# Norm-boundary work spread over the work groups of a phase, in a two-layer hybrid decoder step on eight cores

## The chip, the cores and the metric

The kernel runs on all 8 cores of one Trainium2 chip, each with one of the eight prompt sequences and 16 of the 128 sample rows; no core talks to another. The metric is device time in microseconds of the slowest core.

## What is computed

Two decoder layers are applied to activations of width 1024, for 2048 prompt tokens and 16 sample tokens per core. In each layer every sub-layer stands between two RMS norms, and its output is added to the residual x:

```
x = x + 0.5 * rms_norm(swiglu(rms_norm(x, f1_pre), ...), f1_post)      # FFN 1, inner width 2816
x = x + rms_norm(concat(y_a, y_b, y_c) @ w_out, m_post)                # mixer, from rms_norm(x, m_pre) @ w_in
x = x + 0.5 * rms_norm(swiglu(rms_norm(x, f2_pre), ...), f2_post)      # FFN 2
x = x + rms_norm(sigmoid(rms_norm(x, e_pre) @ e_wg) * (p @ e_wp), e_post)   # per-layer embedding
```

The mixer has three parts: a gated convolution of 3 taps, a spatial mix inside chunks of 128 tokens, and a convolution of 31 taps with a layer norm. Inputs and outputs are float32; the kernel multiplies in bfloat16.

So between two sub-layers there is always a boundary: the post-norm of what was computed, the addition to x, and the pre-norm of the next sub-layer.

## The kernel before

**Tiles and subs.** The tokens of a core are worked in two tiles of 1024, the first with the 16 sample tokens beside it. A tile is cut into subs, the moving columns of a matmul: tile 0 has three, of 400, 384 and 256 columns; tile 1 has two of 512. Activations lie transposed in SBUF: features on partitions (8 blocks of 128, so KC is 8), tokens in the free dimension. The subs form two streams: stream 0 is sub 0, stream 1 the rest.

**Names.** XT holds the residual x in float32. R1 (shown as R) holds H, the normed bfloat16 input of a sub-layer, and in its place later YSB, the sub-layer's output. HIDR holds the hidden values. RING is four slots for weights. PS is the eight PSUM banks: four for products, which rotate, and four for statistics. SCR is six scratch tiles that rotate. SQS holds squares for the statistics of an output.

**Order.** The program is written as one list of operations per engine, in the order in which the Python code calls the helpers, and each engine works its list in order. Line 361 is every matmul, 369 every activation, 372 every tensor_tensor, 375 every scalar_tensor_tensor, 379 every tensor_scalar, 393 every DMA. A semaphore wait stands before an operation where its operands come from another engine.

**Phases.** Each of the four matmul stages of a layer that touch a norm boundary goes through `run_phase` (L643): up (11 weight blocks, two output chunks j in each), down (8 blocks, one output chunk m of 22 matmuls in each), inA of the mixer (2 blocks), out (2 blocks, four chunks of 8 matmuls in each) and the per-layer embedding, `ple_work` (2 blocks, four chunks of 8 + 2 matmuls in each). A call of `work(p, si, slot, sn)` is a work unit: one weight block on one sub. `run_phase` cuts the blocks into a head (H), a middle (M) and a tail (T); where head and tail together are all blocks, they are one (HT). In the middle each block goes over all subs. In a head or a tail all its blocks go over stream 0 first, and then over stream 1, so that the boundary of one stream can be worked beside the matmuls of the other.

**A boundary** is the class `Bnd`. `partA` is a generator: its first step writes Ln and Exp on ScalarE (the inverse root of the mean square, `rstd_inplace`), for all subs of its stream; each further step takes one block m of one sub: a scalar_tensor_tensor on VectorE into SCR, an add into XT on GpSimd, and, where a sub-layer follows, a Square of the new x on ScalarE into H. So stream 0 needs 9 steps; stream 1 needs 17 in tile 0 and 9 in tile 1. `partB` then writes, for each sub, eight column-sum matmuls (PS<-R,ONESB), Ln and Exp, and eight scalar_tensor_tensors that make the next H.

**Where the steps stand.** In a tail, the generator of stream 0 is created after the first work unit of stream 1, and three steps are taken after this and after each later unit of stream 1; what is left is taken before `partB`. The generator of stream 1 is left pending. In the next head three of its steps are taken after each work unit of stream 0, and `resolve_pending` takes the rest and calls `partB`. `step(gen, k)` (L548) takes k steps. `YStats.add` writes a Square into SQS for each output chunk; its matmul (PS<-SQS,ONESB) is written one chunk later.

**Weights.** `wrelease` at the end of a block writes the next weight DMA into GpSimd's list.

Of the kernel before, what the change touches and what calls it, by code (L numbers as in the profile page):

```python
# [15 lines left out]
KC = 8  # L16
# [227 lines left out]
def build_program():  # L244
# [197 lines left out]
    def wload(l, key):  # L442
        i = wst["cursor"]
        assert WSEQ[i] == (l, key), (WSEQ[i], l, key)
        assert i < wst["next"]
        wst["cursor"] += 1
        sl = i % NSLOT
        return RING[sl], f"RING{sl}", i
# [41 lines left out]
    for ti, subs in enumerate(TILES):  # L490
# [37 lines left out]
        streams = [list(range(nsub)), []] if ONE_STREAM else [[0], list(range(1, nsub))]  # L528
# [20 lines left out]
        def step(gen, k):  # L549
            if gen is None:  # L550
                return
            for _ in range(k):
                try:
                    next(gen)
                except StopIteration:
                    return

        def resolve_pending():
            if pend["partB"] is not None:
                step(pend["gen"], 10 ** 6)  # L560
                pend["partB"]()
                pend["gen"] = pend["partB"] = None
# [77 lines left out]
                    rstd_inplace(st2, st2n, n)  # L640
                    h_apply_sub(self.nxt[0], self.nxt[1], si, st2, st2n)

        def run_phase(l, keys, work, head=0, tail=0, ys=None, mk_bnd=None):  # L643
            nk = len(keys)
            if head + tail >= nk:
                blocks = [("HT", list(range(nk)))]
            else:
                blocks = []
                if head:
                    blocks.append(("H", list(range(head))))  # L650
                blocks.append(("M", list(range(head, nk - tail))))
                if tail:
                    blocks.append(("T", list(range(nk - tail, nk))))
            for kind, idxs in blocks:
                if kind == "M":
                    for p in idxs:
                        slot, sn, wi = wload(l, keys[p])
                        for stm in streams:
                            for si in stm:
                                work(p, si, slot, sn)  # L660
                        wrelease(wi)
                    continue
                is_head = "H" in kind
                is_tail = ("T" in kind) and (mk_bnd is not None)
                loaded = [(p,) + wload(l, keys[p]) for p in idxs]
                for (p, slot, sn, wi) in loaded:
                    for si in streams[0]:
                        work(p, si, slot, sn)
                        if is_head:
                            step(pend["gen"], 3)  # L670
                if is_head:
                    resolve_pending()
                genA = None
                bA = mk_bnd(streams[0], ys[0]) if is_tail else None
                for (p, slot, sn, wi) in loaded:
                    for si in streams[1]:
                        work(p, si, slot, sn)
                        if is_tail:
                            if genA is None:
                                ys[0].flush()  # L680
                                genA = bA.partA()
                            step(genA, 3)
                if is_tail:
                    if genA is None:
                        ys[0].flush()
                        genA = bA.partA()
                    step(genA, 10 ** 6)
                    bA.partB()
                    ys[1].flush()
                    bB = mk_bnd(streams[1], ys[1])  # L690
                    pend["gen"] = bB.partA()
                    pend["partB"] = bB.partB
                for (p, slot, sn, wi) in loaded:
                    wrelease(wi)

        def ffn(l, f, gains_post, nxt):
            def up_work(jj, si, slot, sn):
                c0, n = subs[si][0], subs[si][1]
                wv = slot[:, 0:4096].rearrange("p (a k c) -> p a k c", a=2, k=KC)
                for jl in range(2):  # L700
                    j = 2 * jj + jl
                    gp, gpn = bank("mm")
                    up, upn = bank("mm")
                    for k in range(KC):
                        MM(gp[:, 0:n], wv[:, 0, k, jl * 128:(jl + 1) * 128], Hs(si, k), k == 0, k == KC - 1,
                           r=[sn, f"H.{si}.{k}"], w=[gpn])
                    for k in range(KC):
                        MM(up[:, 0:n], wv[:, 1, k, jl * 128:(jl + 1) * 128], Hs(si, k), k == 0, k == KC - 1,
                           r=[sn, f"H.{si}.{k}"], w=[upn])
                    t, tn = scr()  # L710
                    ACT(t[:, 0:n], gp[:, 0:n], AF.Silu, r=[gpn], w=[tn])
                    TT_(HDs(si, j), t[:, 0:n], up[:, 0:n], ALU.mult, r=[tn, upn], w=[f"HID.{si}.{j}"])

            run_phase(l, [(f"f{f}u", jj) for jj in range(11)], up_work, head=2, tail=0)
            mark(f"t{ti}l{l}.f{f}down")
            if f == 1:
                for ch in range(2):
                    for k in range(3):
                        TS(DIAGA[:, ch, k, :], IDENT, vec(l, V_ACW + ch * 3 + k), None, ALU.mult, None,
                           r=["CST", "VEC"], w=[f"DIAGA.{ch}"])  # L720
                    for k in range(31):
                        TS(DIAGC[:, ch, k, :], IDENT, vec(l, V_CCW + ch * 31 + k), None, ALU.mult, None,
                           r=["CST", "VEC"], w=[f"DIAGC.{ch}"])
            S.transfer(Hn, YSBn)
            ys = (YStats(streams[0]), YStats(streams[1]))

            def down_work(m, si, slot, sn):
                c0, n = subs[si][0], subs[si][1]
                wv = slot[:, 0:2816].rearrange("p (j c) -> p j c", j=JC)
                yp, ypn = bank("mm")  # L730
                for j in range(JC):
                    MM(yp[:, 0:n], wv[:, j, :], HDs(si, j), j == 0, j == JC - 1,
                       r=[sn, f"HID.{si}.{j}"], w=[ypn])
                ACT(Ys(si, m), yp[:, 0:n], AF.Copy, r=[ypn], w=[f"YSB.{si}.{m}"])
                ys[0 if si in streams[0] else 1].add(si, yp[:, 0:n], [ypn], n)

            run_phase(l, [(f"f{f}d", m) for m in range(KC)], down_work, head=0, tail=2, ys=ys,
                      mk_bnd=lambda sis, y: Bnd(sis, gains_post, Ys, "YSB", y, nxt))

        prenorm_first(0, G_F1PRE)  # L740

        for l in range(L):
# [71 lines left out]
            def a_work(ch, si, slot, sn):  # L814
# [16 lines left out]
                    TT_(CASN[:, l, ch, :], av[:, npr:n], pc[:, npr:n], ALU.mult, r=[avn, pcn], w=[f"CASN.{l}"])  # L831
                ACT(HDs(si, 12 + ch), pb[:, 0:n], AF.Copy, r=[pbn], w=[f"AB.{si}.{ch}"])
                defer(lambda ch=ch, si=si: conv_a(ch, si))

            run_phase(l, [("inA", 0), ("inA", 1)], a_work, head=2, tail=0)
            defer(None)

# [190 lines left out]
            def out_work(hh, si, slot, sn, ys=ys):  # L1028
                c0, n, t0_, npr, nsa = subs[si]
                wv = slot[:, 0:4096].rearrange("p (k c) -> p k c", k=KC)  # L1030
                for ml in range(4):
                    m = 4 * hh + ml
                    yp, ypn = bank("mm")
                    for k in range(KC):
                        MM(yp[:, 0:n], wv[:, k, ml * 128:(ml + 1) * 128], HDs(si, k), k == 0, k == KC - 1,
                           r=[sn, f"MIX.{si}.{k}"], w=[ypn])
                    ACT(Ys(si, m), yp[:, 0:n], AF.Copy, r=[ypn], w=[f"YSB.{si}.{m}"])
                    ys[0 if si in streams[0] else 1].add(si, yp[:, 0:n], [ypn], n)

            gm = vec(l, G_MPOST, 8)  # L1040
            run_phase(l, [("out", 0), ("out", 1)], out_work, head=0, tail=2, ys=ys,
                      mk_bnd=lambda sis, y, gm=gm, l=l: Bnd(sis, gm, Ys, "YSB", y, (l, G_F2PRE)))
            S.transfer(MIXERn, HIDn)

# [9 lines left out]
            def ple_work(hh, si, slot, sn, ys=ys, wp=wp, psn=psn):  # L1054
# [3 lines left out]
                for ml in range(4):  # L1058
# [6 lines left out]
                    for k in range(2):  # L1065
# [3 lines left out]
                    ACT(t[:, 0:n], gp[:, 0:n], AF.Sigmoid, r=[gpn], w=[tn])  # L1069
                    TT_(Ys2(si, m), t[:, 0:n], pp[:, 0:n], ALU.mult, r=[tn, ppn], w=[f"YSB2.{si}.{m}"])  # L1070
                    ys[0 if si in streams[0] else 1].add(si, Ys2(si, m), [f"YSB2.{si}.{m}"], n)

            nxt = (l + 1, G_F1PRE) if l + 1 < L else None
            ge = vec(l, G_EPOST, 8)
            run_phase(l, [("ewg", 0), ("ewg", 1)], ple_work, head=2, tail=2, ys=ys,
                      mk_bnd=lambda sis, y, ge=ge, nxt=nxt: Bnd(sis, ge, Ys2, "YSB2", y, nxt))
            wrelease(wiP)
            S.transfer(YSB2n, HIDn)
# [75 lines left out]
```

How the kernel before makes its waits and increments, by code:

```python
    def emit(self, name, eng, sems, final_waits=()):  # L222
        waited = {}
        for op in self.ops[name]:
            need = {}
            for d in op.deps:
                key = d.chan if d.chan is not None else d.eng
                if d.val > need.get(key, 0):
                    need[key] = d.val
            for key, v in need.items():
                if waited.get(key, 0) < v:
                    eng.wait_ge(sems[key], v)
                    waited[key] = v
            ins = op.fn(eng)
            if op.chan is not None:
                ins.then_inc(sems[op.chan], 16)
            elif op.signal:
                ins.then_inc(sems[op.eng], 1)
        for key in final_waits:
            if self.chan_cnt.get(key, 0) > 0:
                eng.wait_ge(sems[key], self.chan_cnt[key])
```

## Time and profile before

| | |
|---|---|
| runs shown | 3442.58, 3446.38 and 3711.83 us, median 3446.38 us |
| profiled execution | 3443.01 us; span of its slowest core 3441.5 us |
| spans of the eight cores | 3428.0 to 3441.5 us |
| granted TensorE clock, mean of the slowest core | 0.899 |
| TensorE matmul busy | 2854.7 us, 83% of the span |
| VectorE, ScalarE, GpSimd busy | 28%, 30%, 15% |
| chain that ended last | TensorE 68%, ScalarE 8%, issue 7%, GpSimd 6%, VectorE 6%, DMA 3% |

Times in rows are microseconds from the start of the span. In a row of the timeline stand the start, the length, the engine (PE TensorE's matmuls, ACT ScalarE, DVE VectorE, POOL GpSimd), the line, the operation, written tile <- read tiles, the shape of one, the number of them merged in the row, and in brackets the idle time of the engine just before it with what ended it. Statistics' Ln and Exp are the ACTIVATE rows SCR<-PS and PS<-SCR; a Silu or Sigmoid is SCR<-PS too; the Square of x is R<-XT; the add into x is XT<-XT,SCR. ACT_TABLE_LOAD switches ScalarE's function set. The granted clock is 1 at 2.4 GHz and 0.5 at 1.2 GHz.

### The profile page before, as it was taken

How to read it: one execution, taken by the hardware profiler on the slowest of the kernel's cores; microseconds unless marked ns; L12 is line 12 of the kernel's file. 1: busy time of each engine (PE TensorE's matmuls, PEld its weight loads, DVE VectorE, ACT ScalarE, POOL GpSimd, SP SyncE). 2: the span in 40 equal slices, each digit the busy share in tenths (PEclk: the TensorE clock that was granted, in tenths of full speed). 3: DMA queues.
4: the chain of work that ended last, by engine and by line, in shares of the span. 5: the costliest groups of instructions: out<-in, count | busy, mean ns of one | idle time of the engine just before them, and what ended most of it. 6: DMA issues, size and time to landing. Idle time of an engine off the chain costs nothing.

```text
span 3441.5 us, 44955 instructions; the slowest of 8 cores (3428.0 to 3441.5 us)
## 1 busy us (share of the span) xinstructions
PE 2854.7 (83%) x15028; PEld 1479.9 (43%) x15028; DVE 976.4 (28%) x2235; ACT 1048.2 (30%) x1927; POOL 518.2 (15%) x932
## 2 busy tenths in 40 slices
PE   3998778997699777899639987889967997879984
PEld 1664444663366444466314433334422442324431
DVE  2232523203323261320322325131033123422113
ACT  2123253124412325312431132521243113351133
POOL 0002311002200221100220013110022002220013
PEclk9998898998799889899869998989977998979996
DMA  5433212331243320233153342123313333213321
GB/s 121 77 62 68 51 26 51 73 61 36 38 80 62 65 51 16 50 74 61 36 135 69 62 76 50 23 56 71 61 25 62 70 69 54 52 25 74 63 48 49
DMA packets 43249, 202.29 MB, mean 59 GB/s; under 512 B 9072, under 2 KB 12944, under 8 KB 28144
## 3 DMA queue, kind: packets, MB, share of 16 engines
q0 software_dynamic: 29824, 178.29, 28.6%
q1 hardware_dynamic: 13200, 21.13, 1.9%
q8 instruction: 126, 2.06, 0.2%
q14 instruction: 99, 0.81, 0.1%
HBM read 369.02 MB, written 9.63 MB: 110 GB/s over the span
## 4 chain that ended last, share of the span: by engine, by line
PE 68%; ACT 8%; issue 7%; POOL 6%; DVE 6%; DMA 3%; POOLq 0%; DVEq 0%; ACTq 0%; SPq 0%
PE PS L361 68%; POOL XT L372 4%; DVE SCR L375 3%; ACT L369 3%; ACT SCR L369 2%; DMA XT<-xT 1%; ACT SQS L369 1%; POOL T L372 1%; ACT PS L369 1%; ACT R L369 1%; DVE HIDR L372 1%; DMA PT<-pT 1%; DVE R L375 1%; POOL T L381 1%; POOL RS L372 1%
## 5 line engine op out<-in xcount | busy, mean ns | idle before, releaser
L361 PE MATMUL PS<-R,RING 128*128 128x512 bf16 (+3 forms) x8800 | 1686.6, 350 | 85.0 <-DVE R L375 72.2
L361 PEld LDWEIGHTS PS<-R,RING 128*128 128x128 bf16 x8800 | 878.3, 100 | 876.7 <-issue 251.8
L361 PE MATMUL PS<-HIDR,RING 128*128 128x400 bf16 (+3 forms) x4160 | 776.3, 343 | 0.0
L369 ACT ACTIVATE SCR<-PS 128x512 f32<-128x512 f32 (+3 forms) x688 | 355.6, 518 | 1148.2 <-PE PS L361 1110.1
L372 DVE TENSOR_TENSOR HIDR<-SCR,PS 128x512 bf16<-128x512 f32 (+7 forms) x560 | 326.0, 584 | 1192.8 <-PE PS L361 1035.0
L361 PEld LDWEIGHTS PS<-HIDR,RING 128*128 128x128 bf16 x4160 | 411.8, 99 | 329.6 <-issue 18.2
L372 POOL TENSOR_TENSOR XT<-XT,SCR 128x512 f32<-128x512 f32 (+3 forms) x320 | 326.6, 1054 | 851.1 <-DVE SCR L375 730.4
L393 POOL DMA_DIRECT2D RING<-W x192 | 103.2, 538 | 1940.9 <-PE PS L361 1938.6
L361 PE MATMUL PS<-SQS,ONESB 128*128 128x512 bf16 (+3 forms) x360 | 131.4, 376 | 227.0 <-ACT SQS L369 226.4
L369 ACT ACTIVATE R<-PS 128x512 f32<-128x512 f32 (+3 forms) x240 | 123.0, 513 | 522.8 <-PE PS L361 522.8
L375 DVE SCALAR_TENSOR_TENSOR R<-XT,VECT,PS 128x512 bf16<-128x512 f32 (+3 forms) x320 | 180.5, 638 | 313.2 <-ACT PS L369 289.1
L361 PE MATMUL PS<-R,ONESB 128*128 128x512 bf16 (+3 forms) x280 | 111.2, 436 | 169.0 <-ACT R L369 151.5
L375 DVE SCALAR_TENSOR_TENSOR SCR<-R,VECH,PS 128x512 f32<-128x512 f32 (+3 forms) x160 | 92.7, 639 | 532.3 <-ACT PS L369 525.3
L369 ACT ACTIVATE R<-XT 128x512 bf16<-128x512 f32 (+3 forms) x280 | 152.5, 548 | 197.6 <-POOL XT L372 196.7
L369 ACT ACT_TABLE_LOAD x107 | 137.3, 1283 | 206.8 <-PE PS L361 134.4
L361 PEld LDWEIGHTS PS<-SQS,ONESB 128*128 128x128 bf16 x360 | 36.2, 101 | 284.4 <-issue 265.7
L361 PEld LDWEIGHTS PS<-R,ONESB 128*128 128x128 bf16 x280 | 28.4, 102 | 249.0 <-issue 243.6
L369 ACT ACTIVATE SQS<-PS 128x512 bf16<-128x512 f32 (+3 forms) x240 | 122.4, 510 | 0.0
L361 PE MATMUL PS<-HIDR,DIAGC 128*128 128x384 bf16 (+2 forms) x620 | 116.9, 351 | 4.3 <-DVE HIDR L372 4.3
L361 PEld LDWEIGHTS PS<-HIDR,DIAGC 128*128 128x128 bf16 x620 | 61.8, 101 | 56.3 <-issue 13.8
L379 DVE TENSOR_SCALAR DIAGC<-CST,VECT 128x128 bf16<-128x128 f32 x248 | 71.0, 286 | 26.7 <-DVE DIAGC L379 1.3
L375 DVE SCALAR_TENSOR_TENSOR SCR<-R,VECT,PS 128x512 f32<-128x512 f32 (+3 forms) x80 | 46.3, 638 | 111.7 <-ACT PS L369 108.3
(75 smaller groups left out, 790.6 us busy)
## 6 DMA issues: line engine op xcount, KB each, us to landing
RING<-W POOLq DMA_DIRECT2D x116, 1024.0 KB, 7.7
RING<-W POOLq DMA_DIRECT2D x64, 704.0 KB, 5.9
RING<-W POOLq DMA_DIRECT2D x8, 768.0 KB, 6.3
XT<-xT SPq DMA_DIRECT2D x1, 4096.0 KB, 13.9
yT<-XT SPq DMA_DIRECT2D x1, 4096.0 KB, 11.6
XT<-xT SPq DMA_DIRECT2D x1, 2560.0 KB, 16.4
yT<-XT SPq DMA_DIRECT2D x1, 2560.0 KB, 14.6
RING<-W POOLq DMA_DIRECT2D x4, 512.0 KB, 4.9
```

What stands on the lines that cost most here:

```text
L361: S.add("pe", lambda e: e.matmul(out, lhsT, rhs, start=start, stop=stop), r=r, w=w)
L369: S.add("act", lambda e: e.activation(out=out, in_=in_, func=func, **kw), r=r, w=w)
L372: S.add(eng, lambda e: e.tensor_tensor(out=out, in0=in0, in1=in1, op=op), r=r, w=w)
L375: S.add("dve", lambda e: e.scalar_tensor_tensor(out=out, in0=in0, scalar=scalar, in1=in1, op0=op0, op1=op1), r=r, w=w)
L379: S.add(eng, lambda e: e.tensor_scalar(out=out, in0=in0, scalar1=s1, scalar2=None, op0=op0), r=r, w=w)
L381: S.add(eng, lambda e: e.tensor_scalar(out=out, in0=in0, scalar1=s1, scalar2=s2, op0=op0, op1=op1), r=r, w=w)
L393: S.add(q, lambda e: e.dma_start(out=out, in_=in_), r=r, w=w, chan=chan)
```

## The change

The steps are no longer taken between work units by `run_phase` but by a function `tick()`, which the work functions call at the end of each chunk (up: each j; down: the one m; inA: the unit; out and per-layer embedding: each m, four in a unit). How many steps a tick takes is worked out from the number of steps and of ticks: the parameter `gpc` is the number of ticks in a unit. In a head the ticks begin with the first unit of stream 0. In a tail the generator is created before the second unit of stream 1 rather than after the first, and its first steps are taken at that unit's first tick.

```diff
+        tick_state = {"gen": None, "per": 0}
+        def tick():
+            if tick_state["gen"] is not None:
+                step(tick_state["gen"], tick_state["per"])
+        def gen_steps(sis):
+            return 1 + KC * len(sis)
...
+                if is_head and pend["gen"] is not None:
+                    ngrp = max(1, len(loaded) * len(streams[0]) * gpc)
+                    tick_state["gen"] = pend["gen"]
+                    tick_state["per"] = -(-gen_steps(streams[1]) // ngrp)
                 for (p, slot, sn, wi) in loaded:
                     for si in streams[0]:
                         work(p, si, slot, sn)
-                        if is_head:
-                            step(pend["gen"], 3)
+                tick_state["gen"] = None
                 if is_head:
                     resolve_pending()
                 genA = None
                 bA = mk_bnd(streams[0], ys[0]) if is_tail else None
+                first = True
                 for (p, slot, sn, wi) in loaded:
                     for si in streams[1]:
+                        if is_tail and not first and genA is None:
+                            ys[0].flush()
+                            genA = bA.partA()
+                            ngrp = max(1, len(loaded) * len(streams[1]) * gpc - gpc)
+                            tick_state["gen"] = genA
+                            tick_state["per"] = -(-gen_steps(streams[0]) // ngrp)
                         work(p, si, slot, sn)
-                        if is_tail:
-                            if genA is None:
-                                ys[0].flush()
-                                genA = bA.partA()
-                            step(genA, 3)
+                        first = False
+                tick_state["gen"] = None
```

`tick()` stands at the end of the loop body over j in `up_work` (gpc=2), at the end of `down_work` and of `a_work` (gpc=1), and at the end of the loop body over m in `out_work` and `ple_work` (gpc=4).

Steps per tick that follow from it, with the number of ticks in which they can be taken:

| | tile 0 before | tile 0 after | tile 1 before | tile 1 after |
|---|---|---|---|---|
| up head | 3, 3, rest 11 | 5 at each of 4 | 3, 3, rest 3 | 3 at each of 4 |
| inA head | 3, 3, rest 11 | 9 at each of 2 | 3, 3, rest 3 | 5 at each of 2 |
| embedding head | 3, 3, rest 11 | 3 at each of 8 | 3, 3, rest 3 | 2 at each of 8 |
| down tail | 3 after units 1 to 3 of 4 | 3 after units 2 to 4 | 3, 3, rest 3 | 9 after unit 2 of 2 |
| out and embedding tail | 3 after units 1 to 3 of 4 | 1 at each of 12 | 3, 3, rest 3 | 3 at each of 4 |

## Rows read from the trace of the kernel before

**Rows 1.** TensorE's waits: line, waited for, total us, times, longest us

```profile
PE PS L361 <- ACT SQS L369: 226.4, 67, 51.5
PE PS L361 <- ACT R L369: 151.5, 178, 5.6
```

**Rows 2.** Timeline, end of a down phase of tile 1

```profile
2030.69 4.91 PE L361 MATMUL PS<-HIDR,RING 128*128 128x512 bf16 x22
...
2031.63 1.28 ACT L369 ACT_TABLE_LOAD   x1
...
2035.33 9.83 POOL L372 TENSOR_TENSOR XT<-XT,SCR 128x512 f32<-128x512 f32 x8 [18.73 <-DVE SCR L375]
...
2046.77 0.60 ACT L369 ACTIVATE SCR<-PS 128x512 f32<-128x512 f32 x1 [0.82 <-PE PS L361]
```

**Rows 3.** Timeline, end of a down phase of tile 0

```profile
297.34 2.56 PE L361 MATMUL PS<-HIDR,RING 128*128 128x256 bf16 x22
...
298.21 1.28 ACT L369 ACT_TABLE_LOAD   x1
...
310.83 0.50 ACT L369 ACTIVATE SCR<-PS 128x400 f32<-128x400 f32 x1
```

**Rows 4.** Timeline, start of an up phase of tile 1

```profile
2245.30 0.60 ACT L369 ACTIVATE SCR<-PS 128x512 f32<-128x512 f32 x1
...
2249.44 1.28 ACT L369 ACT_TABLE_LOAD   x1
...
2253.16 2.49 POOL L372 TENSOR_TENSOR XT<-XT,SCR 128x512 f32<-128x512 f32 x2 [21.23 <-DVE SCR L375]
...
2260.66 7.38 POOL L372 TENSOR_TENSOR XT<-XT,SCR 128x512 f32<-128x512 f32 x6 [5.01 <-DVE SCR L375]
...
2269.62 1.28 ACT L369 ACT_TABLE_LOAD   x1 [0.81 <-PE PS L361]
```

**Rows 5.** Timeline, start of an up phase of tile 0

```profile
534.27 0.50 ACT L369 ACTIVATE SCR<-PS 128x400 f32<-128x400 f32 x1
...
538.04 1.28 ACT L369 ACT_TABLE_LOAD   x1
...
541.40 1.95 POOL L372 TENSOR_TENSOR XT<-XT,SCR 128x384 f32<-128x384 f32 x2 [15.70 <-DVE SCR L375]
...
547.79 11.22 POOL L372 TENSOR_TENSOR XT<-XT,SCR 128x384 f32<-128x384 f32 x14 [4.44 <-DVE SCR L375]
...
559.60 1.28 ACT L369 ACT_TABLE_LOAD   x1
```

**Rows 6.** Timeline, end of an out phase of tile 1

```profile
2216.32 1.28 ACT L369 ACT_TABLE_LOAD   x1
...
2217.34 1.89 PE L361 MATMUL PS<-HIDR,RING 128*128 128x512 bf16 x8
...
2231.92 3.84 ACT L369 ACTIVATE R<-XT 128x512 bf16<-128x512 f32 x6
...
2236.38 0.60 ACT L369 ACTIVATE SCR<-PS 128x512 f32<-128x512 f32 x1 [0.62 <-PE PS L361]
```

**Rows 7.** Timeline, TensorE at the end of an out phase of tile 0

```profile
503.14 1.03 PE L361 MATMUL PS<-HIDR,RING 128*128 128x256 bf16 x8
...
509.69 0.37 PE L361 MATMUL PS<-SQS,ONESB 128*128 128x256 bf16 x1 [5.52 <-ACT SQS L369]
509.86 1.91 PE L361 MATMUL PS<-HIDR,RING 128*128 128x256 bf16 x8
```

**Rows 8.** Busy time by stretch: PE, PEld, DVE, ACT, POOL (count), granted clock, DMA share, GB/s

```profile
503.10:504.30 1.20, 1.07 (x9) 0.68 (x7) 0.00 (x0) 1.19 (x2) 0.00 (x0) 1.00 0.00 0
509.70:511.80 2.10, 2.10 (x11) 1.44 (x12) 0.07 (x1) 0.29 (x2) 2.10 (x3) 0.50 0.00 0
```

**Rows 9.** Timeline, embedding phase of tile 1: a square of the head, the table load behind it

```profile
2516.67 0.63 ACT L369 ACTIVATE SQS<-HIDR 128x512 bf16<-128x512 f32 x1 [0.95 <-DVE HIDR L372]
...
2553.30 1.28 ACT L369 ACT_TABLE_LOAD   x1 [0.81 <-PE PS L361]
```

More of the change, by code:

```diff
@@ L641, in partB, with run_phase @@
                     h_apply_sub(self.nxt[0], self.nxt[1], si, st2, st2n)
-        def run_phase(l, keys, work, head=0, tail=0, ys=None, mk_bnd=None):
+        def run_phase(l, keys, work, head=0, tail=0, ys=None, mk_bnd=None, gpc=1):
             nk = len(keys)
@@ L712, in up_work @@
                     TT_(HDs(si, j), t[:, 0:n], up[:, 0:n], ALU.mult, r=[tn, upn], w=[f"HID.{si}.{j}"])
-            run_phase(l, [(f"f{f}u", jj) for jj in range(11)], up_work, head=2, tail=0)
+                    tick()
+            run_phase(l, [(f"f{f}u", jj) for jj in range(11)], up_work, head=2, tail=0, gpc=2)
             mark(f"t{ti}l{l}.f{f}down")
@@ L735, in down_work @@
                 ys[0 if si in streams[0] else 1].add(si, yp[:, 0:n], [ypn], n)
+                tick()
             run_phase(l, [(f"f{f}d", m) for m in range(KC)], down_work, head=0, tail=2, ys=ys,
@@ L833, in a_work @@
                 defer(lambda ch=ch, si=si: conv_a(ch, si))
+                tick()
             run_phase(l, [("inA", 0), ("inA", 1)], a_work, head=2, tail=0)
@@ L1038, in out_work @@
                     ys[0 if si in streams[0] else 1].add(si, yp[:, 0:n], [ypn], n)
+                    tick()
             gm = vec(l, G_MPOST, 8)
-            run_phase(l, [("out", 0), ("out", 1)], out_work, head=0, tail=2, ys=ys,
+            run_phase(l, [("out", 0), ("out", 1)], out_work, head=0, tail=2, ys=ys, gpc=4,
                       mk_bnd=lambda sis, y, gm=gm, l=l: Bnd(sis, gm, Ys, "YSB", y, (l, G_F2PRE)))
@@ L1071, in ple_work @@
                     ys[0 if si in streams[0] else 1].add(si, Ys2(si, m), [f"YSB2.{si}.{m}"], n)
+                    tick()
             nxt = (l + 1, G_F1PRE) if l + 1 < L else None
             ge = vec(l, G_EPOST, 8)
-            run_phase(l, [("ewg", 0), ("ewg", 1)], ple_work, head=2, tail=2, ys=ys,
+            run_phase(l, [("ewg", 0), ("ewg", 1)], ple_work, head=2, tail=2, ys=ys, gpc=4,
                       mk_bnd=lambda sis, y, ge=ge, nxt=nxt: Bnd(sis, ge, Ys2, "YSB2", y, nxt))
```

## Prediction, made before the changed kernel was built

> **What bounds the kernel now.** I read the list of TensorE's waits first. The long totals are waits for ScalarE: 226.4 us for squares in SQS (51.5 of them once, at the start) and 151.5 us for squares in R [rows 1]. Those squares belong to the norm boundaries that the generators write out. Then I read the timeline at each kind of boundary. The reader is to see the same chain everywhere: ScalarE's Ln and Exp, a scalar_tensor_tensor on VectorE, an add into XT on GpSimd, a Square on ScalarE, a column-sum matmul. Its slow link is GpSimd: eight adds of 512 columns take 9.83 us, 1.23 each [rows 2]. The phase after it cannot start before the next Ln. So a boundary costs what lies between its first Ln and that next Ln and is not covered by matmuls. Two facts of the timeline decide the rest. The down and out phases give VectorE and GpSimd no work of their own: the eight adds run in one piece as soon as Ln and Exp are done [rows 2], wherever the later steps stand in the program. And ScalarE works in program order, so a Square that waits for an add holds up the Silu, Sigmoid or Copy written after it: in the out phase such squares stop TensorE for 5.52 us [rows 7].
>
> **The change part by part.** No instruction is added or removed, and no DMA moves past another: weight loads are still issued after each block's adds on GpSimd. Only the place of the generator steps changes.
>
> *Down tails, tile 1 (4 boundaries).* Stream 1 has two work units here. Before, the generator starts after the first and takes three steps. Now ngrp is 2 - 1 = 1, so all nine steps are taken at the end of the second unit. The Ln moves behind the second unit's Copy and Square. That unit is 22 matmuls, 4.91 us, plus a pause of 0.04 [rows 2]. The table load moves from 2031.63 to about 2036.58, the add chain, continuous in both, moves with it, and so does the Ln at 2046.77: +4.95 each, **+19.8 us**. Nothing covers it: the matmuls that did are now over when the chain starts. Upper end: the longer silence also lowers the clock of what follows, +1.5 each.
>
> *Down tails, tile 0 (4).* Four units; the start moves from after the first to after the second, of 256 columns: 22 matmuls, 2.56 us with the drain, 2.45 from start to start. The Ln at 310.83 ends the chain begun by the table load at 298.21 [rows 3], GpSimd-bound as above: +2.45 each, **+9.8 us**.
>
> *Up heads, tile 1 (3).* The pending generator used to step 3, 3 and then drain 3 after the fourth Silu; now it steps 3, 3, 3 after the first three. Gain: the first add can come earlier. The first Silu ends at 2245.90, the old table load was at 2249.44, so 3.5 us. Cost: each batch of adds must be followed by square, Silu, product on VectorE and scalar_tensor_tensor before the next can start. One such trip is seen: the first batch ends at 2255.65, the second starts at 2260.66, 5.0 us [rows 4], in which there is one table load of 1.28 and two products. With one product 4.4, without the table load 3.1. New chain: 2245.9 + 3.72 to the first add (as 2249.44 to 2253.16) + 9.87 for eight adds + 4.4 + 3.1 = 2267.1, against 2268.04 now: -1.0 each, **-3 us**. The eager expectation, that six adds of 1.23 vanish under matmuls, fails because ScalarE is held during each batch.
>
> *Up heads, tile 0 (3).* 17 steps in 5, 5, 5, 2 instead of 3, 3, 11. Start 3.3 us earlier (first Silu ends 534.77, old table load 538.04), first add 3.36 later at 538.13; 16 adds 13.2 (1.95 + 11.22); three trips instead of one of 4.44: 3.95 with the table load, then 2.7 and, with 256 columns, 2.4. End 560.3 against 559.01 [rows 5]: +1.3 each, **+4 us**.
>
> *a_work heads (4).* No activation table changes and one trip in both orders, so 3+6 adds or 5+3 end alike: **0**; bounds -1 and +1 each.
>
> *Out tails, tile 1 (2).* The start moves one m-chunk later (8 matmuls, 1.9 us), so table load 2218.3, first add 3.7 later, 9.83 of adds, 2231.8, last square 0.8, last Copy and Square 1.1: 2233.7. Now the Ln stands at 2236.38, because six squares wait until TensorE's delayed last chunk is copied and then run in one piece, 3.84 us [rows 6]. **-2.7 each, -5.4 us**.
>
> *Out tails, tile 0 (2).* One step per m-chunk. The pause of 5.52 us [rows 7] becomes two: one for table load, Ln, Exp and a Copy, one for the first add, 1.4 us each. That frees 2.7. The eight matmuls behind the pause took 1.91 us instead of 1.03 [rows 7], at a granted clock of 0.50, 1.2 GHz, where it was 1.00, 2.4 GHz, before the pause [rows 8]: another 0.9 if two short pauses don't lower it. Ends: -2.7 and -4.4; I take -3.6, since the clock fell only after the long pause: **-7.2 us**. 
>
> *Per-layer-embedding phases (4 heads, 4 tails).* Here VectorE has a product in every m-chunk, so trips multiply. Head, tile 1: steps 2 per chunk. The square that now precedes the table load ends at 2517.3, first add 2521.0, adds 9.84, four trips 4.4 + 3 x 3.1 = 13.7, 2544.6, square 0.8, three chunks of ten matmuls and a column sum at 0.22 [rows 2], 7.2: 2552.6 against 2553.30 [rows 9]. About -0.7 at full clock, +2.5 at half: I take 0. Tails: eight single-add trips in tile 0 against two long batches and a drain; the same working gives -1 for the first layer and nothing for the others. **-1 us** in all, bounds -6 and +12. The last phase of all ends in 16 adds on GpSimd either way.
>
> **Sum.** 19.8 + 9.8 - 3 + 4 + 0 - 5.4 - 7.2 - 1 = **+17 us**. The rows are from an execution of 3443.0 us (span 3441.5); its end would be 3460. The median of the runs shown, 3446.4, lies 3.4 above it, so the forecast is **3462 us**: half a per cent slower, which a measurement of this kernel (it tells about 2%) would call no change.
>
> **The rivals.**
> (1) *The heads do hide the adds.* If ScalarE's order cost nothing, three heads of tile 1 would save six adds (7.4 us) each, three of tile 0 some 9 of their last 11.2 us of adds [rows 5], four embedding heads 8 each: -81, with the +17 of the tails 3382 us. For: the drains are really there, TensorE idle. Against: rows 4 show the Silus of the third and fourth product waiting behind squares and a table load, 5.0 us after the add. 7 in 100; half of what it holds lies beyond -2%.
> (2) *Slower: the half clock becomes the bound.* Place: the up heads. A piece of 16 matmuls takes 3.5 us at 0.22 and 7.0 at 1.2 GHz; the trip and the three adds between two pieces last 3.1 + 3.7 = 6.8 us. While a piece is shorter than that, the chain hides it. From the point where the clock stays at 0.50 between pieces and a piece begins only when the batch before it has ended, TensorE is the bound: three pieces lose 3.5 each, 10.5 us in each of six up heads, 63 us; with the +17 that is 3526. For: such stretches show 0.50 already [rows 8]. Against: TensorE has four PSUM banks, two pieces, ahead of ScalarE, and 7.0 hardly exceeds 6.8. 4 in 100.
> (3) *Shorter pauses keep the clock up.* In this kernel: pauses of 5 to 8 us in the out and embedding phases are cut into ones of 1 to 4 us, and each of the ten saves the 0.9 us that rows 7 show and one like it behind it: 10 to 15 us, 3449 us. That is also what the skill's rule on gaps would make of it; only one of the phases has a row for it. 15 in 100.
> (4) *The later start of the down tails is partly covered*, say half of its 29.6 us, by a chain that I overlook in the stretch behind: 3447 us. Rows 2 and 3 show none: the first matmul behind waits for the last link. 6 in 100.
>
> **How the numbers follow.** Forecast 68 in 100 (3462, its own range 3448 to 3476). Range **3436 to 3488**: it takes in (3), (4), the upper ends of the down tails and of the embedding phases (+6 +12), and leaves out (1) and (2). Faster by over 2% (below 3377): 0.03, half of (1). Slower by over 2% (above 3515): 0.03, most of (2). Within: 0.94.
>
> **What would show it.** In tile 1's down tails the table load stands after the last Copy and Square, and no add of XT runs beside the 22 matmuls: Ln to Ln unchanged, 5 us later. In the up heads the adds come in batches 2, 3, 3 (tile 1) and 4, 5, 5, 2 (tile 0) with 3 to 4.4 us between. In the out tail of tile 0 the wait of 5.52 us is gone. TensorE's total wait for squares in SQS falls, that for squares in R or the statistics rises. I am wrong if the adds run on without trips (then faster), or if the granted clock, 0.90 on average now, falls below 0.88 (then slower).

## The result and the profile after

The changed kernel took 3470.03 us in the median of 39 runs, against 3445.75 us in 42 runs of the kernel before; the ratio is 1.0044 [1.0025, 1.0063], or 9 to 22 us on 3446. (Both medians hold runs that one die spent at a lower clock, which the ratio leaves out; the experiments' medians hold them too, so for each I give the ratio and the times of its other runs.) The forecast was 3462 us, from +17 us. The profiled execution took 3458.22 us, 15.2 above the one the forecast was summed against.

The page of the kernel after: span and busy times.

```profile
span 3456.7 us, 44850 instructions; the slowest of 8 cores (3444.2 to 3456.7 us)
PE 2855.3 (83%) x15028; PEld 1479.9 (43%) x15028; DVE 973.6 (28%) x2235; ACT 1046.0 (30%) x1927; POOL 521.4 (15%) x932
PE 67%; ACT 9%; issue 7%; POOL 7%; DVE 6%; DMA 3%; DVEq 0%; POOLq 0%; ACTq 0%; SPq 0%
```

No engine's busy time moved by over 0.7%, so the 15 us are idle time. The waits say where (engine and tile waiting, what it waited for, total us, times, longest).

```profile
PE PS L361 <- ACT SQS L369: 242.3, 81, 50.1
PE PS L361 <- ACT R L369: 150.8, 146, 8.1
ACT R L369 <- POOL XT L372: 240.7, 252, 9.7
```

The first answers to 226.4, the second to 151.5 of [rows 1]. The third is ScalarE's own wait, of Squares of x for GpSimd's adds:

```profile
ACT R L369 <- POOL XT L372: 196.7, 243, 7.2
```

That is the kernel before; 44 us more of ScalarE's time now stand behind adds. It names the link, not the loss: in e1 below it is 237.2 us, and that kernel is faster than the one before.

The boundaries, one kind after the other, in the timeline of the slowest core. First the end of a down phase in tile 1, which answers to [rows 2]:

```profile
2030.93 0.38 PE L361 MATMUL PS<-SQS,ONESB 128*128 128x512 bf16 x1
...
2035.90 0.59 PE L361 MATMUL PS<-SQS,ONESB 128*128 128x512 bf16 x2
2036.16 0.60 ACT L369 ACTIVATE R<-PS 128x512 f32<-128x512 f32 x1 [3.88 <-PE PS L361]
2036.33 4.91 PE L361 MATMUL PS<-HIDR,RING 128*128 128x512 bf16 x22
...
2041.34 0.60 ACT L369 ACTIVATE R<-PS 128x512 f32<-128x512 f32 x1 [4.09 <-PE PS L361]
2041.83 0.59 ACT L369 ACTIVATE SQS<-PS 128x512 bf16<-128x512 f32 x1
2042.44 1.28 ACT L369 ACT_TABLE_LOAD   x1
...
2046.14 9.83 POOL L372 TENSOR_TENSOR XT<-XT,SCR 128x512 f32<-128x512 f32 x8 [23.91 <-DVE SCR L375]
...
2048.33 0.58 PE L361 MATMUL PS<-R,ONESB 128*128 128x512 bf16 x1 [6.88 <-ACT R L369]
...
2057.58 0.60 ACT L369 ACTIVATE SCR<-PS 128x512 f32<-128x512 f32 x1 [0.83 <-PE PS L361]
```

The 22 matmuls end before the table load; before, they ran beside it. From the table load to the next Ln it is 15.14 us in both kernels (2031.63 to 2046.77 before). TensorE now stands still for 6.88 us at its head. (The R<-PS rows are the Copies of the products.) The same for tile 0, which answers to [rows 3]; table load to Ln is 12.8 us here and 12.6 there:

```profile
299.11 1.28 ACT L369 ACT_TABLE_LOAD   x1
...
302.52 7.96 POOL L372 TENSOR_TENSOR XT<-XT,SCR 128x400 f32<-128x400 f32 x8 [17.30 <-DVE SCR L375]
...
311.89 0.50 ACT L369 ACTIVATE SCR<-PS 128x400 f32<-128x400 f32 x1 [0.73 <-PE PS L361]
```

The start of an up phase in tile 1, which answers to [rows 4]:

```profile
2255.18 1.28 ACT L369 ACT_TABLE_LOAD   x1
...
2258.90 2.50 POOL L372 TENSOR_TENSOR XT<-XT,SCR 128x512 f32<-128x512 f32 x2 [13.84 <-DVE SCR L375]
...
2265.81 3.72 POOL L372 TENSOR_TENSOR XT<-XT,SCR 128x512 f32<-128x512 f32 x3 [4.41 <-DVE SCR L375]
...
2272.51 3.71 POOL L372 TENSOR_TENSOR XT<-XT,SCR 128x512 f32<-128x512 f32 x3 [2.98 <-DVE SCR L375]
...
2277.86 1.28 ACT L369 ACT_TABLE_LOAD   x1 [0.38 <-PE PS L361]
```

The brackets are GpSimd's idle time between batches: 4.41 and 2.98 us. These are the round trips: add, Square, Silu, product, scalar_tensor_tensor. In tile 0, answering to [rows 5], there are three of them:

```profile
533.72 3.86 POOL L372 TENSOR_TENSOR XT<-XT,SCR 128x384 f32<-128x384 f32 x4 [12.37 <-DVE SCR L375]
...
541.53 4.55 POOL L372 TENSOR_TENSOR XT<-XT,SCR 128x384 f32<-128x384 f32 x5 [3.96 <-DVE SCR L375]
...
548.38 3.45 POOL L372 TENSOR_TENSOR XT<-XT,SCR 128x256 f32<-128x256 f32 x5 [2.30 <-DVE SCR L375]
...
554.12 1.40 POOL L372 TENSOR_TENSOR XT<-XT,SCR 128x256 f32<-128x256 f32 x2 [2.29 <-DVE SCR L375]
```

The end of an out phase in tile 0, which answers to [rows 7]: the single wait of 5.52 us became two of 1.74 and 1.49. The eight matmuls behind the first take 1.03 us, where behind the long one they took 1.91; the granted clock of that stretch is 1.00 (row of the busy times by stretch below, with the columns of [rows 8]), where it was 0.50. The first layer:

```profile
507.38 0.27 PE L361 MATMUL PS<-SQS,ONESB 128*128 128x256 bf16 x1 [1.74 <-ACT SQS L369]
...
507.49 1.03 PE L361 MATMUL PS<-HIDR,RING 128*128 128x256 bf16 x8
...
510.02 0.27 PE L361 MATMUL PS<-SQS,ONESB 128*128 128x256 bf16 x1 [1.49 <-ACT SQS L369]
510.13 1.46 PE L361 MATMUL PS<-HIDR,RING 128*128 128x384 bf16 x8
```

Then the same place in the second layer, on the same core, where the eight matmuls of 384 columns behind the second pause take 2.76 us instead of 1.46, at a granted clock of 0.50:

```profile
1374.61 0.37 PE L361 MATMUL PS<-SQS,ONESB 128*128 128x256 bf16 x1 [1.48 <-ACT SQS L369]
1374.78 2.76 PE L361 MATMUL PS<-HIDR,RING 128*128 128x384 bf16 x8
```

```profile
507.50:508.50 1.00, 1.00 (x9) 0.68 (x7) 1.00 (x3) 0.00 (x0) 0.89 (x1) 1.00 0.02 8
1374.80:1377.30 2.50, 2.50 (x9) 1.16 (x8) 0.99 (x2) 1.10 (x4) 2.50 (x4) 0.50 0.00 0
```

The second layer is the rule and the first the exception. This stretch occurs twice on each of eight cores; in fifteen of the sixteen the granted clock behind the second pause is 0.50 and the matmuls start 0.320 us apart, and only on this core in the first layer is it 1.00 and 0.162. Behind the first pause it is 1.00 in all sixteen.

To add up over the whole execution I took, on each core, the start of every chain of scalar_tensor_tensors that makes the next H (R<-XT, line 375; there are 30 such chains), the differences between neighbours, and their medians over the eight cores. Summed by kind, change against the kernel before, in us:

| kind of boundary | forecast | after |
|---|---|---|
| down tails, tile 1 (4) | +19.8 | +5.4, +5.3, +6.4, +5.4: +22.6 |
| down tails, tile 0 (4) | +9.8 | +2.6, +2.2, +2.7, +2.3: +9.7 |
| up heads, tile 1 (3) | -3 | -1.1, -0.5, -1.1: -2.6 |
| up heads, tile 0 (3) | +4 | +1.0, +2.0, +0.7: +3.6 |
| inA heads (4) | 0 | -1.9 |
| out tails, tile 1 (2) | -5.4 | -2.6, -3.1: -5.7 |
| out tails, tile 0 (2) | -7.2 | -3.5, -2.0: -5.4 |
| embedding phases, start and end | -1 | heads +1.3 (tile 0) and -2.7 (tile 1), tails before an up phase -4.6, start, change of tile and end +0.7: -5.3 |
| all | +17 | +15 |

A stretch between two chains also holds the matmul phase that lies ahead of the boundary, which varies by itself: the first down tail of tile 0 comes out +2.8 in e3 and +2.2 in e4, where the down tails are the old ones. Where that matters below, I start the stretch at the first matmul of the phase in question.

### The profile page after: what moved, and what is told of

It reads as the page before. It is cut to its first block, busy times and chain, and to the rows that moved or that the text cites. A ratio compares the mean times of both kernels' runs of the same rounds, so it can differ in the third digit from the quotient of the medians.

```text
span 3456.7 us, 44850 instructions; the slowest of 8 cores (3444.2 to 3456.7 us)
## 1 busy us (share of the span) xinstructions
PE 2855.3 (83%) x15028; PEld 1479.9 (43%) x15028; DVE 973.6 (28%) x2235; ACT 1046.0 (30%) x1927; POOL 521.4 (15%) x932
## 4 chain that ended last, share of the span: by engine, by line
PE 67%; ACT 9%; issue 7%; POOL 7%; DVE 6%; DMA 3%; DVEq 0%; POOLq 0%; ACTq 0%; SPq 0%
PE PS L361 67%; POOL XT L372 5%; ACT L369 3%; DVE SCR L375 3%; ACT SCR L369 2%; DMA XT<-xT 1%; ACT SQS L369 1%; POOL T L372 1%; ACT PS L369 1%; DVE HIDR L372 1%; DMA PT<-pT 1%; ACT R L369 1%; POOL T L381 1%; DVE R L375 1%; POOL RS L372 1%
## 5 line engine op out<-in xcount | busy, mean ns | idle before, releaser
L361 PE MATMUL PS<-SQS,ONESB 128*128 128x512 bf16 (+3 forms) x360 | 130.9, 375 | 247.5 <-ACT SQS L369 242.3
L375 DVE SCALAR_TENSOR_TENSOR R<-XT,VECT,PS 128x512 bf16<-128x512 f32 (+3 forms) x320 | 180.5, 638 | 242.3 <-ACT PS L369 225.2
L369 ACT ACTIVATE R<-XT 128x512 bf16<-128x512 f32 (+3 forms) x280 | 153.2, 547 | 241.0 <-POOL XT L372 240.7
L361 PE MATMUL PS<-R,ONESB 128*128 128x512 bf16 (+3 forms) x280 | 97.4, 415 | 152.7 <-ACT R L369 146.1
```

What stands on the lines that cost most here:

```text
L361: S.add("pe", lambda e: e.matmul(out, lhsT, rhs, start=start, stop=stop), r=r, w=w)
L369: S.add("act", lambda e: e.activation(out=out, in_=in_, func=func, **kw), r=r, w=w)
L375: S.add("dve", lambda e: e.scalar_tensor_tensor(out=out, in0=in0, scalar=scalar, in1=in1, op0=op0, op1=op1), r=r, w=w)
```

## The experiments

**e1: down tails as before, all else changed.** The generator is again created after the first unit of a down tail, with three steps after each unit.

```diff
+                old = (gpc == 1)
                 for (p, slot, sn, wi) in loaded:
                     for si in streams[1]:
-                        if is_tail and not first and genA is None:
+                        if is_tail and not old and not first and genA is None:
...
                         work(p, si, slot, sn)
                         first = False
+                        if is_tail and old:
+                            if genA is None:
+                                ys[0].flush()
+                                genA = bA.partA()
+                            step(genA, 3)
```

> The changed kernel, with the down tails alone put back: the generator starts after the first work unit of stream 1 and takes 3 steps after each unit, as before the change. Theory A (the forecast's: the down tails lose 4.95 us four times and 2.45 us four times, because the add chain only starts later): 30 us less than the changed kernel, 3428 to 3432 us, that is 14 to 17 us less than the kernel before, and in the trace the down boundaries stand as in the kernel before. Rival B (the loss is spread over all phases by the waits between ticks, and the down tails only show it): at most 10 us less than the changed kernel, 3448 or more.

Measured: 3431.5 to 3434.9 us, ratio 0.9961 [0.9947, 0.9976]. The eight down boundaries went back to within 0.8 us of the kernel before, and nothing else moved by over 1.5. The sum of the boundary medians is 34 us below that of the changed kernel, its whole time some 27; its slowest core stands further above the others (3411.2 to 3433.1 us). Either way the later down tails cost more than the whole change does, and the rest of it gains some 13 us.

**e2: the kernel before, with only the down tails later.** The opposite edit; `late_start` is a new parameter of `run_phase` that only the down phases set.

```diff
+                units = 0
+                per = 3 if not late_start or len(streams[1]) > 1 else 9
                 for (p, slot, sn, wi) in loaded:
                     for si in streams[1]:
+                        if late_start and is_tail and units == 1:
+                            ys[0].flush()
+                            genA = bA.partA()
                         work(p, si, slot, sn)
-                        if is_tail:
+                        units += 1
+                        if is_tail and not (late_start and units == 1):
...
-                            step(genA, 3)
+                            step(genA, per)
```

> The kernel before, with only the down tails changed: the generator of stream 0 starts before the second work unit of stream 1, its first steps are taken at that unit's end (3 a unit in tile 0, 9 in tile 1). Theory A: 30 us more than the kernel before, 3475 us, so more than the whole change costs. Rival B: 5 to 15 us more, 3450 to 3460.

Measured: 3480.7 and 3482.6 us for the two lowest, some 36 above the kernel before, where 30 had been expected. The ratio, 1.0165 [1.0118, 1.0211], is +41 to +73 us; it takes in runs of 3509 and 3516 us, in which two cores end 16 us or more above the other six, at a granted clock of 0.881 to 0.884 where those have 0.888 to 0.893. The profiled run is the lowest one. The boundaries give tile 0 +4.7, +2.6, +2.6, +2.6 and tile 1 +5.9, +5.2, +5.2, +4.9: 33.8. Some 2 of the first +4.7 stand in the phases ahead of the down phase. The timeline at a tail of tile 1 has the chain itself unchanged, eight adds in 9.82 us, 3.71 after the table load as in [rows 2] (3.70):

```profile
2049.67 1.28 ACT L369 ACT_TABLE_LOAD   x1
...
2053.38 9.82 POOL L372 TENSOR_TENSOR XT<-XT,SCR 128x512 f32<-128x512 f32 x8 [23.91 <-DVE SCR L375]
```

**e3: only the heads changed.** As e1, but with `old = True`, so that the out and embedding tails are as before too.

```diff
-                old = (gpc == 1)
+                old = True
```

> The changed kernel with all tails put back (down, out, embedding), so that only the heads are interleaved. Theory A (each batch of adds costs a trip over ScalarE and VectorE of 3.1 to 4.4 us, which eats what the earlier start gives): 0 to 3 us from the kernel before, 3442 to 3449. Rival C (the heads hide their adds, the tails lose it again): 40 to 80 us less than the kernel before, 3370 to 3405. Rival D (the heads are what makes the change slower): 10 us or more above, 3456 and up.

Measured: 3447.2 to 3451.6 us, ratio 1.0006 [0.9995, 1.0018]. The heads by themselves are worth nothing, within 0.2%. The rival that they hide the adds (3382 us) falls, and so does the one that a half clock makes them the bound (3526 us). Against e1 this puts the gain of the out and embedding tails at some 15 us.

**e4: the same as e1, with each Square of x written one tick later.** If ScalarE's order is what makes a trip out of every batch, then the Square that waits for an add must not stand ahead of the next Silu. Nothing is computed differently; partB still comes after all squares.

```diff
+        late = []
+        def late_squares():
+            todo, late[:] = list(late), []
+            for fn in todo:
+                fn()
         def step(gen, k):
             if gen is None:
                 return
+            late_squares()
             for _ in range(k):
                 try:
                     next(gen)
                 except StopIteration:
-                    return
+                    break
+            if k > 1000:
+                late_squares()
...
-                            ACT(Hs(si, m), XT[:, m, c0:c0 + n], AF.Square, r=[f"XT.{si}.{m}"], w=ww)
+                            late.append(lambda si=si, m=m, c0=c0, n=n, ww=ww: ACT(
+                                Hs(si, m), XT[:, m, c0:c0 + n], AF.Square, r=[f"XT.{si}.{m}"], w=ww))
```

> The first of these kernels (changed, down tails put back), and the Square of each step is written one tick later: a tick first writes the squares of the batch before it, then its own scalar_tensor_tensors and adds. So ScalarE no longer stands behind an add of its own tick when it comes to the next Silu or Sigmoid. Theory A (ScalarE's order makes the trip of 3.1 to 4.4 us): the adds of a head run nearly in one piece, an up head ends 6 to 7 us earlier in six places, an inA head 3 us in four, an embedding head 12 to 15 us in four and its tail 5 to 10 in three: 80 to 120 us less than the kernel without this, 3310 to 3350. Rival E (GpSimd's pace of 1.23 us an add, or VectorE's order, sets the end): 0 to 20 us less, 3410 to 3430.

Measured: 3296.7 to 3301.9 us, ratio 0.9575 [0.9559, 0.9591]: 133 us below e1, more than expected. The up head of tile 1, whose adds came in three batches in the changed kernel:

```profile
2163.81 18.29 PE L361 MATMUL PS<-R,RING 128*128 128x512 bf16 x64 [2.02 <-DVE R L375]
...
2170.99 1.28 ACT L369 ACT_TABLE_LOAD   x1
...
2174.70 9.92 POOL L372 TENSOR_TENSOR XT<-XT,SCR 128x512 f32<-128x512 f32 x8 [13.83 <-DVE SCR L375]
...
2186.06 1.28 ACT L369 ACT_TABLE_LOAD   x1 [0.66 <-PE PS L361]
```

All eight adds run in one piece, all but the last 2.5 us of it beside 64 matmuls in one piece. From the first table load to the one of partB it is 15.07 us; in the kernel after, 22.68. Three of the waits:

```profile
PE PS L361 <- ACT SQS L369: 179.6, 64, 46.1
PE PS L361 <- ACT R L369: 99.9, 127, 11.1
ACT R L369 <- POOL XT L372: 71.7, 147, 1.7
```

ScalarE's wait for adds falls from 240.7 to 71.7 us and its longest from 9.7 to 1.7. Against e1, the six up heads gain 47 us by the boundaries, the four embedding heads 44, the embedding tails with an up phase behind them 22, inA heads 12, out tails 8. Part of it is in the matmuls themselves: TensorE's busy time falls from 2852.1 to 2826.0 us, and the mean granted clock of the slowest core rises from 0.905 to 0.916.

**e5: the kernel before, with only the late squares.** The same edit as in e4, made to the kernel before.

> The kernel before (three steps after each work unit, the rest drained), with the squares written one call of the generator later, and nothing else. Theory A (ScalarE's order is one half, the place of the steps the other: drained adds stay behind the last products on VectorE): the drains of 6 to 14 adds stay, only the stall in front of them shrinks, 2 to 4 us at each of some 20 boundaries: 15 to 60 us less than the kernel before, 3385 to 3430. Rival F (late squares do all of it, even placement nothing): 130 us or more less, 3290 to 3315.

Measured: 3370.8 to 3374.9 us, ratio 0.9791 [0.9767, 0.9814]. The late squares alone gain 71 to 75 us, above what was expected, and the theory that the placement of the steps then no longer matters falls: e4 is still 74 us below by the two ratios. (That is the placement in the heads and in the out and embedding tails together.) Its up head shows what is left, six adds that only come with the drain (3.32 us of idle time ahead of them), where e4 has all eight in one piece:

```profile
2206.67 2.49 POOL L372 TENSOR_TENSOR XT<-XT,SCR 128x512 f32<-128x512 f32 x2 [18.06 <-DVE SCR L375]
...
2212.48 7.38 POOL L372 TENSOR_TENSOR XT<-XT,SCR 128x512 f32<-128x512 f32 x6 [3.32 <-DVE SCR L375]
```

**e6: e4 with three blocks in the down tails** in place of two, so that stream 1 has more matmuls beside the chain.

```diff
-            run_phase(l, [(f"f{f}d", m) for m in range(KC)], down_work, head=0, tail=2, ys=ys,
+            run_phase(l, [(f"f{f}d", m) for m in range(KC)], down_work, head=0, tail=3, ys=ys,
```

> The kernel with late squares and the old down tails, with three weight blocks instead of two in the tail of a down phase, so that the generator of stream 0 has one more block of stream 1 beside it. Theory A (the down boundary costs what of the add chain of 9.83 us is not beside matmuls): up to 4.5 us less at each of the four down boundaries of tile 1 and about 2 in tile 0, 20 to 26 us less than without this, 3272 to 3280. Rival G (three of the four weight slots are held longer, so that the next phase waits for its weights): nothing gained, or slower, 3295 to 3320.

Measured: 3275.1 and 3277.4 us for the two lowest, a third at 3316.1; ratio 0.9546 [0.9463, 0.963]. By the boundaries the down tails of tile 1 gain 3.7 to 4.8 us each against e4 and those of tile 0 2.5 to 4.8; the embedding heads behind them give back 0.8 to 2.4 each, the inA heads of tile 0 2.1 and 1.2. All boundaries together are 23 us below e4. TensorE's wait for the squares in R is what went:

```profile
PE PS L361 <- ACT R L369: 72.5, 96, 11.2
```

These are the lowest times of all versions, by the interval 3.7 to 5.4% below the kernel before. The intervals of e4 and e6 overlap; that e6 is the faster of the two rests on the boundaries.

**e7: the changed kernel with the late squares**, down tails later as in the change. The same edit as in e4.

> The changed kernel as it is, its down tails too, with late squares. Theory A (the loss of the down tails comes from the place of the first step alone, and has nothing to do with ScalarE standing behind adds): 30 us more than the kernel with late squares and the old down tails, 3325 to 3332. Rival H (the down tails lose because the squares are in ScalarE's way there too): at most 10 us more, 3298 to 3308.

Measured: 3327.2 and 3328.2 us for the two lowest and 3363.9 for the profiled one, in which two cores end 24 us or more above the others; ratio 0.9692 [0.9616, 0.9768]. The later down tails cost some 28 us with late squares too (3327.7 against 3299.5). Their price does not hang on the trips, which it should not if it is the start of an uninterrupted chain that moves.

**e8: e1 with two steps per tick in the up heads of tile 1.** One more trip per head, with no more work.

```diff
                     tick_state["per"] = -(-gen_steps(streams[1]) // ngrp)
+                    if keys[0][0] in ("f1u", "f2u") and len(streams[1]) == 1:
+                        tick_state["per"] = 2
```

> The changed kernel with the old down tails (squares not late), and in the up heads of tile 1 alone two steps per tick instead of three: batches of 1, 2, 2 and 3 adds instead of 2, 3 and 3, so one more trip over ScalarE and VectorE. Theory A: each of the three up heads of tile 1 is 3.1 us longer, 9 us in all, 3440 to 3444; in the trace only those three boundaries move. Rival I (a more even placement is better or neutral): 0 or less at these three boundaries.

Measured: 3435.6 to 3441.4 us and one of 3466.8, ratio 0.9988 [0.9961, 1.0014], where e1 had 0.9961. The whole time does not tell 9 us sharply; the boundaries do (of this run on cores 4 to 7). The three up heads of tile 1 are 2.96, 3.02 and 3.25 us longer than in e1 and the three of tile 0 moved by 0.01. Some other stretches moved by up to 2.1 us, so it is the trip that is isolated here, not the whole time. The rows show one trip more:

```profile
2244.79 1.26 POOL L372 TENSOR_TENSOR XT<-XT,SCR 128x512 f32<-128x512 f32 x1 [13.84 <-DVE SCR L375]
...
2250.46 2.49 POOL L372 TENSOR_TENSOR XT<-XT,SCR 128x512 f32<-128x512 f32 x2 [4.41 <-DVE SCR L375]
...
2255.94 2.48 POOL L372 TENSOR_TENSOR XT<-XT,SCR 128x512 f32<-128x512 f32 x2 [2.98 <-DVE SCR L375]
...
2261.40 3.71 POOL L372 TENSOR_TENSOR XT<-XT,SCR 128x512 f32<-128x512 f32 x3 [2.98 <-DVE SCR L375]
```

The last bracket, 2.98, is the price of one trip, and it is, within 0.3, what each head lost.

## Why the prediction was right, and where it was off

**The sum: right in part by luck.** +15 for +17 holds two misses that cancel: the down tails came out some 3 us above the forecast and the embedding phases 4 below. One slip of the working is its last step: +17 on the median of 3446.4 is 3463.4 us, not 3462.

**Down tails, tile 1: right, a little small.** +22.6 measured for +19.8. The chain is as long as before and starts one unit later; e1 gives it back, e2 makes it alone. From the first matmul of the down phase to the table load it is 5.18 us more at all four, in the change and in e2, and from the table load to the next H nothing (0.01). The forecast's 4.95 was 22 matmuls and a pause. What it left out are the column sums between the units: two of them stand ahead of the last 22 matmuls (the row of x2 above), and from one Copy to the next it is 2041.34 - 2036.16 = 5.18 us. The rest of +22.6, 1.9 us and 1.2 of it at the boundary that came to 6.4, lies ahead of the down phases; e4, with the old down tails, has +1.1 at the same place. The upper end named for a lower clock behind the silence (+1.5 each) was not reached.

**Down tails, tile 0: right.** +9.7 for +9.8. Within the down phase it is +2.6 to +2.7 each, 10.6 in all.

**Up heads: right, and by the mechanism named.** The batches are 2, 3, 3 and 4, 5, 5, 2 as forecast, and the gaps 4.41, 2.98 and 3.96, 2.30, 2.29 where 4.4, 3.1 and 3.95, 2.7, 2.4 stood. (The sign that named 3 to 4.4 us between batches was too high for tile 0.) e8 shows that the price of a trip is additive, e4 that the trips come from ScalarE's order: with the waiting Squares moved behind the next Silu they vanish. That is also what the eager expectation lacked. It was not false that six adds per head can hide under matmuls. It needs a second edit, after which the interleaving of heads and tails is worth 74 us.

**Out tails: right in sum, -11.1 for -12.6; in tile 0 partly by luck.** In tile 1 they are -2.6 and -3.1 for -2.7 each. In tile 0 they are -3.5 and -2.0 for -3.6 each. From the first matmul of the out phase's stream 1 the medians are -3.5 and -3.4 there, so the rest of the second layer's shortfall, 1.4, lies ahead of the tail. But the -3.6 was put together wrongly. It took 2.7 from the long pause and 0.9 from a clock that stays up. The clock did not: behind the second short pause it stood at 0.50 in fifteen of sixteen cases, and eight matmuls of 384 columns paid 1.30 us more (2.76 for 1.46), where in the kernel before two chunks of 256 columns paid 0.88 and 0.34 (1.91 and 1.37 for 1.03). What made up for it are two later pauses that the working did not have, of 0.32 and 0.83 us; they are gone too. TensorE's pauses there were 5.52 + 0.32 + 0.83 us and are 1.74 + 1.48, which is 3.45 less and about what was gained. By the Trainium skill (TensorE: Matmul & The Clock Gate, section on HAM oscillation) a burst behind an idle gap pays at half rate. The trace agrees for the pause of 5.52 us (1.91 us for 1.03) and in fifteen of sixteen cases for the second short one (2.76 for 1.46). Behind the first short one it shows no such price (1.03 us).

**Embedding phases: the term that was mis-sized.** -1 forecast, -5 measured. The heads of tile 1 gave -1.2 and -1.5, where the working gave -0.7 and I took 0. The tails before an up phase gave -2.2 and -2.4; for tile 1 I had put down nothing. e3, which has the old tails, stands at +0.9 there where e1 stands at -2.1, so those 3 us come from the tail. The working did not price the idle time of GpSimd between the old batches. These are the adds of that tail in the kernel before:

```profile
2576.72 2.48 POOL L372 TENSOR_TENSOR XT<-XT,SCR 128x512 f32<-128x512 f32 x2 [25.01 <-DVE SCR L375]
...
2592.57 7.39 POOL L372 TENSOR_TENSOR XT<-XT,SCR 128x512 f32<-128x512 f32 x6 [13.37 <-ACT SQS L369]
```

And these are the second and third batch after:

```profile
2598.26 3.71 POOL L372 TENSOR_TENSOR XT<-XT,SCR 128x512 f32<-128x512 f32 x3 [4.42 <-ACT SQS L369]
...
2604.97 3.71 POOL L372 TENSOR_TENSOR XT<-XT,SCR 128x512 f32<-128x512 f32 x3 [2.99 <-ACT SQS L369]
...
2611.55 1.28 ACT L369 ACT_TABLE_LOAD   x1
```

One gap of 13.37 us became two trips of 4.42 and 2.99, 6.0 less. The first add comes 2.2 later, and the table load of partB stands 2.87 us behind the last add, behind the Sigmoid, product and Square of the last chunk, where it stood 1.59 behind it: in all -2.4. e1 has the same two gaps (4.42, 2.99), and e3 has the long one again (14.0 to 14.2). In tile 0 the -2.2 is the middle of two groups, -3.0 on cores 0 to 3 and -0.6 to -1.3 on the others; on core 0 the last eight matmuls of the tail take 1.03 us and on core 4 1.91, at the half clock. What decides between the two was not isolated.

**The waits named as signs: wrong.** The prediction said that TensorE's total wait for squares in SQS falls and that for squares in R rises. They went 226.4 to 242.3 and 151.5 to 150.8. e1 takes them apart: 250.8 and 119.4. So the heads and the out and embedding tails moved some 32 us of waiting out of R and 24 into SQS, and the later down tails put some 31 back into R. My reading, which no run isolates, is that the drains with their squares used to run while TensorE stood, and that squares of the output now queue behind squares that wait for adds. The sum of the steps was right although this sign was not, because it was worked out per boundary and not from the totals.

**The rivals.** (1) and (2) fell with e3. (3) fell at the one place that had a row for it: the shorter pauses kept the clock up in one case of sixteen. The ten phases did give 3 us more than forecast, not 10 to 15, and the part of it that is explained is idle time between adds. The mean granted clock of the slowest core rose from 0.899 to 0.901 only. (4) fell: neither in the change nor in e2 is any of the later start covered.

## What to carry to other kernels

- Spreading work over more points of a schedule costs a round trip at every point if one of its operations waits for a slower engine and stands ahead of that engine's next feed in an in-order list. Here each cost 3.0 us, and the interleaving came out at zero. Write the waiting operation one point later first; then spread.
- The start of an uninterrupted dependent chain is worth its full shift: starting a tail's chain one work unit later cost that unit with its column sums, 5.18 us four times and 2.6 four times. Check what a "spread evenly" formula does where there are only two units.
- When a change moves the total little, add up boundary by boundary. +32, +4 and -21 us were in these +15. Start each stretch at the phase itself, so that what lies ahead of it stays out.

## What the runs showed that was not expected

- Moving the Squares gained 133 us, 3299.5 against 3432.7, where 3310 to 3350 had been expected, 80 to 120. TensorE's busy time fell by 26 us with it, 2852.1 to 2826.0 for the same 15028 matmuls, at a mean granted clock of 0.916 for 0.905. The expectation had counted trips only.
- Cutting one pause of 5.52 us into two short ones did not keep the clock. The pause of 1.74 us left it at 1.00 and the next eight matmuls of 256 columns at 1.03 us. The one of 1.49 us, which comes 1.14 us of matmuls later, left it at 0.50 in fifteen cases of sixteen, and eight matmuls of 384 columns at 2.76 us for 1.46. The slowest core's first layer, taken alone, would have shown the opposite. Longer runs of matmuls between the two pauses were not tried.
